# A transformer block in float32: feed-forward norms summed on DVE and rooted in token form, running square sums one tile late

## The diff under test

- In a feed-forward's head TensorE makes no square sums. DVE copies the first square to PSUM bank 6 and adds the other seven there; ScalarE copies the sum to SBUF (SUMF). TensorE takes token products from it behind block 1, ScalarE roots 128 x 8 values, DVE takes their reciprocal, TensorE spreads them behind block 2 (bank 7), and ScalarE copies them to FRSTD. The first unit of gate and up is taken out of ScalarE's loop, and in it the roundings of blocks 2 and 3 stand around the root. In the first feed-forward the eight squares come behind the eight HHI tiles and DVE's eight additions behind the eight HLO tiles.
- In the down products and the second block's output products DVE adds the square of the tile before, ahead of its wait for the current tile. The last tile's square isn't added to SQSUM: TensorE makes token products of SQSUM and, to other columns, of the square, and DVE adds the two (copy, addition, 128 x 8 or 128 x 12), before ScalarE's root.
- SQSUM and the square's slot are zeroed earlier, ahead of the loops.

```diff
--- before.py
+++ after.py
@@ -330,15 +330,32 @@
...
                 self.order = [(g, t) for t in range(KT) for g in range(len(groups))]
-                dve = ["rstd"] + [f"h{g}_{t}" for g, t in self.order[:2]]
+                dve = ["first", "both", "rstd"] + [f"h{g}_{t}" for g, t in self.order[:2]]
                 for k_, (g, t) in enumerate(self.order):
...
-        def token_sums(pe, blocks, out):
+        def token_sums(pe, blocks, out, src):
             for m, (g, b) in enumerate(blocks):
-                mm = pe.matmul(out[:, 2 * m:2 * m + 2], SQSUM[g][:, b * P:(b + 1) * P], ones[:, 0:2], start=True, stop=True)
+                mm = pe.matmul(out[:, 2 * m:2 * m + 2], src[g][:, b * P:(b + 1) * P], ones[:, 0:2], start=True, stop=True)
             return mm
+        def late_sums(pe, st, blocks, out, before):
+            parts = [g for g, b in blocks if b == 0]
+            i = before.dve.times - 1
+            for g in parts:
+                pe.wait_ge(*before.dve.at(f"{'ab'[g]}1", i))
+            token_sums(pe, blocks, out, SQSUM)
+            for g in parts:
+                pe.wait_ge(*before.act.at(f"{'sc'[g]}q1", i))
+            token_sums(pe, blocks, out[:, 2 * KB:], [t[:, 1, :] for t in SQT]).then_inc(*st.pe.inc("sum"))
+        def both_sums(dve, st, w, out):
+            dve.wait_ge(*st.pe.at("sum"))
+            dve.tensor_copy(ROOTN[:, 0:w], out[:, 0:w]).then_inc(*st.dve.inc("first"))
+            dve.wait_ge(*st.dve.at("first"))
+            dve.tensor_tensor(ROOTN[:, 0:w], ROOTN[:, 0:w], out[:, 2 * KB:2 * KB + w], ALU.add).then_inc(*st.dve.inc("both"))
@@ -346,12 +363,13 @@
...
         def token_roots(act, blocks, sums):
+            sums = ROOTN if sums is None else sums
             return act.activation(ROOTN[:, 0:2 * len(blocks)], sums[:, 0:2 * len(blocks)], ACT.Sqrt, scale=1.0 / D, bias=EPS[:, 0:1])
-        def norm_tensor(pe, nm):
+        def norm_tensor(pe, nm, before):
             st = nm.st
+            late_sums(pe, st, nm.blocks, bank[3], before)
             st.enter(pe, "pe")
-            token_sums(pe, nm.blocks, bank[5]).then_inc(*st.pe.inc("sum"))
             pe.wait_ge(*st.dve.at("rstd"))
@@ -359,8 +377,8 @@
...
             st.enter(act, "act")
-            act.wait_ge(*st.pe.at("sum"))
-            token_roots(act, nm.blocks, bank[5]).then_inc(*st.act.inc("std"))
+            act.wait_ge(*st.dve.at("both"))
+            token_roots(act, nm.blocks, None).then_inc(*st.act.inc("std"))
             for k_, (g, t) in enumerate(nm.order):
@@ -375,6 +393,7 @@
...
             w = 2 * len(nm.blocks)
+            both_sums(dve, st, w, bank[3])
             dve.wait_ge(*st.act.at("std"))
@@ -407,13 +426,14 @@
...
                 self.gain, self.updates = norm_col, updates
-                self.pre = Stage(k, KT if updates else 0, [f"sum{t}" for t in range(KT)], [f"{n}{t}" for t in range(KT) for n in ("hi", "sq")] + ["std"],
-                                 [f"{n}{t}" for t in range(KT) for n in (["x"] if updates else []) + ["lo"]] + ["rstd"])
+                names = lambda *kinds: [f"{n}{t}" for t in range(KT) for n in kinds]
+                self.pre = Stage(k, KT if updates else 0, ("sum", "spread"), (names("hi", "sq") if updates else names("hi") + names("sq")) + ["copied", "table", "std", "rstd"],
+                                 (names("x", "lo", "add") if updates else names("lo") + names("add")) + ["root"])
                 self.up = Stage(k, 4, (), ("silu0", "hi0", "silu1", "hi1"), ("gate0", "up0", "mul0", "lo0", "gate1", "up1", "mul1", "lo1"), FT // 2)
...
                 self.down = Stage(k, self.nb, (), [f"{n}{z}" for z in range(2) for n in ("sq", "cq")[:len(self.parts)]],
-                                  [f"{n}{z}" for z in range(2) for n in ("x", "a", "b")[:1 + len(self.parts)]], FFN_OUT_LOOPS)
+                                  [f"{n}{z}" for z in range(2) for n in ("a", "b")[:len(self.parts)] + ("x",)], FFN_OUT_LOOPS)
@@ -423,7 +443,7 @@
...
         SILU = fa("SILU", [P, 2, T])
-        FSTD, FRSTD = fa("FSTD", [P, T]), fa("FRSTD", [P, T])
+        SUMF, FRSTD = fa("SUMF", [P, T]), fa("FRSTD", [P, T])
         upper = fa.at
@@ -431,12 +451,6 @@
...
         SQ4, HF = na("SQ4", [P, 4, T]), na("HF", [P, 4, T])
-        def square_sum(pe, f, t):
-            st = f.pre
-            pe.wait_ge(*st.act.at(f"sq{t}"))
-            pe.matmul(bank[7], ones, SQ4[:, t % 4, :], start=t == 0, stop=t == KT - 1).then_inc(*st.pe.inc(f"sum{t}"))
@@ -446,8 +460,12 @@
...
             act.activation(HHI[:, t, :], X[:, t, :], ACT.Copy, scale=col(f.gain, t)).then_inc(*st.act.inc(f"hi{t}"))
+        def squared_scalar(act, f, t):
+            st = f.pre
             if t >= 4:
-                act.wait_ge(*st.pe.at(f"sum{t - 4}"))
+                act.wait_ge(*st.dve.at(f"add{t - 4}"))
             act.activation(SQ4[:, t % 4, :], X[:, t, :], ACT.Square).then_inc(*st.act.inc(f"sq{t}"))
@@ -456,6 +474,18 @@
...
                                      op1=ALU.subtract).then_inc(*st.dve.inc(f"lo{t}"))
+        def added_vector(dve, f, t):
+            st = f.pre
+            dve.wait_ge(*st.act.at(f"sq{t}"))
+            if t:
+                dve.wait_ge(*st.dve.at(f"add{t - 1}"))
+                dve.tensor_tensor(bank[6], bank[6], SQ4[:, t % 4, :], ALU.add).then_inc(*st.dve.inc(f"add{t}"))
+            else:
+                dve.tensor_copy(bank[6], SQ4[:, 0, :]).then_inc(*st.dve.inc("add0"))
+        TOKENS = [(0, b) for b in range(BLOCKS)]
@@ -471,17 +501,20 @@
...
-                if t and not f.updates:
-                    square_sum(pe, f, t - 1)
                 pe.wait_ge(*pre.dve.at(f"lo{t}"))
...
                     lambda t: HLO[:, t, :], WHOLE, first_ready).then_inc(k.blocks_used, 1)
-            square_sum(pe, f, KT - 1)
             for q in range(1, 4):
...
                         lambda t: HLO[:, t, :], WHOLE).then_inc(k.blocks_used, 1)
+                if q == 1:
+                    pe.wait_ge(*pre.act.at("copied"))
+                    token_sums(pe, TOKENS, bank[5], [SUMF]).then_inc(*pre.pe.inc("sum"))
+                if q == 2:
+                    pe.wait_ge(*pre.dve.at("root"))
+                    spread_roots(pe, TOKENS).then_inc(*pre.pe.inc("spread"))
             with pe.Fori(1, FT // 2) as i:
@@ -506,28 +539,52 @@
...
                 a = "ab"[c]
-                act.wait_ge(*st.dve.before(f"{a}{n}", i))
+                act.wait_ge(*(st.dve.at(f"{a}0", i) if n else st.dve.before(f"{a}1", i)))
                 act.activation(SQT[c][:, n, :], x[:, i * 2 + n, :], ACT.Square).then_inc(*st.act.inc(f"{'sc'[c]}q{n}"))
+        def no_squares(dve, n):
+            for c in range(n):
+                dve.memset(SQSUM[c][:, :], 0.0)
+                ins = dve.memset(SQT[c][:, 1, :], 0.0)
+            return ins
...
             for c in range(len(parts)):
-                dve.wait_ge(*st.act.at(f"{'sc'[c]}q{n}", i))
-                dve.tensor_tensor(SQSUM[c][:, :], SQSUM[c][:, :], SQT[c][:, n, :], ALU.add).then_inc(*st.dve.inc(f"{'ab'[c]}{n}"))
+                if n:
+                    dve.wait_ge(*st.act.at(f"{'sc'[c]}q0", i))
+                else:
+                    dve.wait_ge(*st.act.before(f"{'sc'[c]}q1", i))
+                dve.wait_ge(*(st.dve.at(f"{'ab'[c]}0", i) if n else st.dve.before(f"{'ab'[c]}1", i)))
+                dve.tensor_tensor(SQSUM[c][:, :], SQSUM[c][:, :], SQT[c][:, 1 - n, :], ALU.add).then_inc(*st.dve.inc(f"{'ab'[c]}{n}"))
...
             st, pre = f.up, f.pre
-            act.wait_ge(*pre.pe.at(f"sum{KT - 1}"))
-            act.activation(FSTD[:, :], bank[7], ACT.Sqrt, scale=1.0 / D, bias=EPS[:, 0:1]).then_inc(*pre.act.inc("std"))
-            with act.Fori(0, FT // 2) as i:
-                for n in range(2):
+            def unit(n, i, head=()):
+                if not head:
                     block_out(act, st.b0 + 2 * n, i, 4)
                     round_block(act, st.b0 + 2 * n + 2, i, 4)
+                act.wait_ge(*st.dve.at(f"gate{n}", i))
+                act.activation(SILU[:, n, :], bank[2 * n], ACT.Silu).then_inc(*st.act.inc(f"silu{n}"))
+                if not head:
+                    round_block(act, st.b0 + 2 * n + 3, i, 4)
+                act.wait_ge(*st.dve.at(f"mul{n}", i))
+                act.activation(GHI[:, i * 2 + n, :], bank[2 * n + 1], ACT.Copy).then_inc(*st.act.inc(f"hi{n}"))
+            block_out(act, st.b0)
+            round_block(act, st.b0 + 2)
+            act.wait_ge(*pre.dve.at(f"add{KT - 1}"))
+            act.activation(SUMF[:, :], bank[6], ACT.Copy).then_inc(*pre.act.inc("copied"))
+            act.activation(ROOTN[:, 2 * KB:], EPS[:, 0:2], ACT.Sqrt).then_inc(*pre.act.inc("table"))
+            act.wait_ge(*pre.pe.at("sum"))
+            token_roots(act, TOKENS, bank[5]).then_inc(*pre.act.inc("std"))
+            round_block(act, st.b0 + 3)
+            act.wait_ge(*pre.pe.at("spread"))
+            act.activation(FRSTD[:, :], bank[7], ACT.Copy).then_inc(*pre.act.inc("rstd"))
```

(53 more changed lines are left out.)

## The computation

```python
def rms_norm(x, g):
    xf = x.astype(jnp.float32)
    y = xf * lax.rsqrt(jnp.mean(xf * xf, axis=-1, keepdims=True) + RMS_EPS)
    return y.astype(x.dtype) * g

def swiglu(h, w_in, w_out):
    gate, up = _split_last(h @ w_in, (D_FF, D_FF))
    return (jax.nn.silu(gate) * up) @ w_out
...
def first_block(x, ffn1_norm, ffn1_w_in, ...
        x = x + 0.5 * swiglu(rms_norm(x, ffn1_norm[l]), ffn1_w_in[l], ffn1_w_out[l])
        h = rms_norm(x, mix_norm[l])
...
        merged = g_a * (y_a @ w_proj_rwkv[l]) + g_b * (y_b @ w_proj_attn[l])
        x = x + merged @ w_out[l]
        x = x + 0.5 * swiglu(rms_norm(x, ffn2_norm[l]), ffn2_w_in[l], ffn2_w_out[l])
    return x
...
    for l in range(DEPTH_2):
        x, ctx = hybrid_layer(
...
    return rms_norm_2(x, final_norm_w)
```

## Baseline

| what | value |
|---|---|
| time, median of 3 runs (2711.44 to 2714.48) | 2713.34 us |
| time of the profiled execution | 2713.71 us |
| its span | 2711.9 us |
| mean granted TensorE clock (share of full) | 0.974 |
| TensorE busy, of the span | 94% |
| DVE / ScalarE / GpSimd busy | 46% / 41% / 30% |
| TensorE busy from 24 to 60 us / from 60 to 260 us | 35.96 of 36 / 200 of 200 us |
| TensorE's wait for WLO in the first feed-forward's head, at 31.30 us | 0.47 us |
| granted clock from 394 to 400 us / from 400 to 404 us / from 406 to 408 us | 0.55 / 0.50 / 1.00 |
| spread of four token blocks at 396.42 us (8 matmul records) | 2.07 us |
| reciprocal on 128 x 512 (twice) | 3.35 us |
| table load / silu / GHI copy / rounding of a block on ScalarE | 1.28 / 0.60 / 0.60 / 1.06 us |
| DVE product with a PSUM operand, 128 x 512 | 0.70 us |
| WLO of a block on GpSimd | 2.40 us |
| SQX ends before the mix norm / SQCTX ends before layer 2's norm | 391.65 / 2300.98 us |

### Its profile

How to read it: one execution, slowest core, us unless ns; L and a number is a source line. 1 busy time by engine, 2 the same in 40 slices (tenths; PEclk the granted TensorE clock), 3 DMA queues, 4 the chain that set the end, 5 groups by cost and what they waited for, 6 DMA issues and landing times.

```text
span 2711.9 us, 50491 instructions
## 1 busy us (share of the span) xinstructions
PE 2539.5 (94%) x19698; PEld 2038.6 (75%) x19698; DVE 1255.3 (46%) x1975; ACT 1104.8 (41%) x1876; POOL 807.8 (30%) x342
## 2 busy tenths in 40 slices
PE   8999989999999999898999999989988989888997
PEld 6888877878787887776878888868776668666676
DVE  3222133445353537344342222236765774576675
ACT  4444224434343434544334443233246652335662
POOL 3444433323333233212434444422221002133002
PEclk9999999999999999998999999989999999899999
DMA  4333332222222222111333323321110001122002
GB/s 136 93 93 93 102 92 82 72 78 71 79 64 80 62 88 78 55 39 48 108 112 93 93 93 95 106 62 48 54 54 24 2 1 61 40 62 73 21 2 70
DMA packets 52007, 188.51 MB, mean 70 GB/s; under 512 B 5760, under 2 KB 6016, under 8 KB 51712
## 3 DMA queue, kind: packets, MB, share of 16 engines
q1 hardware_dynamic: 50688, 181.74, 22.0%
q10 hardware_dynamic: 1152, 4.26, 0.5%
HBM read 183.88 MB, written 2.10 MB: 69 GB/s over the span
## 4 chain that ended last, share of the span: by engine, by line
issue 72%; POOL 14%; PE 10%; DVE 2%; ACT 1%; POOLq 1%; DMA 0%; DVEq 0%; SPq 0%; ACTq 0%
POOL WLO L2499 14%; PE psum L312 2%; PE psum L314 2%; PE psum L313 2%; PE psum L2261 1%; PE psum L2240 1%; PE psum L2276 1%; PE psum L2246 0%; DVE MX L2331 0%; DVE RN L1964 0%; POOLq L2496 0%; ACT PX L2298 0%; PE psum L2077 0%; PE psum L1880 0%; POOLq L2498 0%
## 5 line engine op out<-in xcount | busy, mean ns | idle before, releaser
L2499 POOL TENSOR_TENSOR WLO<-RAW,WHI 128x1024 fp32r<-128x1024 f32 x334 | 802.7, 2404 | 1873.6 <-ACT WHI L300 1873.5
L300 ACT ACTIVATE WHI<-RAW 128x1024 fp32r<-128x1024 f32 x336 | 356.1, 1060 | 1022.8 <-PE psum L314 715.9
L312 PE MATMUL psum<-HHI,WHI 128*128 128x512 f32 x872 | 354.2, 406 | 15.9 <-DVE HLO L457 10.5
L313 PE MATMUL psum<-HLO,WHI 128*128 128x512 f32 x872 | 346.6, 397 | 0.0
L314 PE MATMUL psum<-HHI,WLO 128*128 128x512 f32 x872 | 346.5, 397 | 0.0
L312 PE MATMUL psum<-H2HI,WHI 128*128 128x512 f32 (+1 forms) x536 | 199.7, 373 | 23.8 <-DVE CIN L1999 9.5
L312 PEld LDWEIGHTS psum<-HHI,WHI 128*128 128x128 f32 x872 | 165.0, 189 | 60.4 <-issue 19.9
L313 PEld LDWEIGHTS psum<-HLO,WHI 128*128 128x128 f32 x872 | 165.1, 189 | 42.6 <-issue 3.9
L314 PEld LDWEIGHTS psum<-HHI,WLO 128*128 128x128 f32 x872 | 165.0, 189 | 39.9
L313 PE MATMUL psum<-H2LO,WHI 128*128 128x512 f32 (+1 forms) x536 | 192.7, 359 | 0.0
L314 PE MATMUL psum<-H2HI,WLO 128*128 128x512 f32 (+1 forms) x536 | 192.3, 359 | 0.0
(11 more groups left out here) (401 smaller groups left out, 5038.7 us busy)
## 6 DMA issues: line engine op xcount, KB each, us to landing
RAW<-in_wstream SPq DMA_DIRECT2D x336, 512.0 KB, 3.6
X<-in_xT SPq DMA_DIRECT2D x8, 256.0 KB, 6.2
out_T<-OUT SPq DMA_DIRECT2D x4, 512.0 KB, 2.7
W3S<-in_lora ACTq DMA_DIRECT2D x5, 384.0 KB, 3.1
XC<-in_ctxT ACTq DMA_DIRECT2D x1, 1024.0 KB, 7.3
TRIG<-in_trig ACTq DMA_DIRECT2D x1, 960.0 KB, 9.2
FCC<-in_first SPq DMA_DIRECT2D x1, 576.0 KB, 8.0
LVL<-in_levels SPq DMA_DIRECT2D x1, 384.0 KB, 8.4
```

The source lines that it names most:

```text
L300: act.activation(WHI[:, q % 2, :], RAW[:, q % 2, :], ACT.Copy).then_inc(rounded, 1)
L312: pe.matmul(out, tile_of(WHI, slot, u), hi(kt), start=first and last[0], stop=False)
L313: pe.matmul(out, tile_of(WHI, slot, u), lo(kt), start=False, stop=False)
L2499: pool.tensor_tensor(WLO[:, s, :], RAW[:, s, :], WHI[:, s, :].bitcast(F32), ALU.subtract)\
```

## Measured

| | before | changed |
|---|---|---|
| time, median | 2713.34 us | 2699.89 us |
| range of its runs | 2711.44 to 2716.73 | 2698.97 to 2702.88 |
| span of the profiled execution | 2711.9 us | 2699.2 us |
| mean granted clock | 0.974 | 0.975 |

What follows compares the result with a forecast made beforehand. TensorE was taken to set the time, busy for almost all of both feed-forwards. Heads 3.0 + 2.0 and tails 10.3 made 15.3 us, taken as 14.3 for possible lower-clock token products: 2699 us, between 2691 and 2706.

Steps and rivals of the forecast that it cites:

- Tails: Four norm tails, where TensorE waits for a chain of DVE, TensorE and ScalarE: 10.3 us sooner in all.
- mix 2.2: Before the mix norm: root straight from the square, at 393.5 instead of 395.76, 2.2 us sooner.
- layers 3.5 and 3.5: Two norms with six context blocks: root 1.4 + 0.6 us after 2300.98 instead of at 2306.62, 3.5 us each.
- final 1.1: Final norm: no slow addition there, only 0.69 us, so a gain of 1.1 us.
- Heads, gross: Feed-forward heads: each of eight tiles loses a square sum on TensorE, 0.86 us a tile, 6.9 us in all.
- Where the token products stand: Feed-forward heads: added token products on TensorE cost an estimated 1.1 us at full clock.
- the wait for WLO: Feed-forward head: TensorE's 0.5 us wait for WLO is given back.
- The spread: Feed-forward heads: the added spread on TensorE costs an estimated 1.3 us at full clock.
- Heads, net: Feed-forward heads after added costs: about 2 us gained in the first, 3.0 us in the second.
- the wait before block 4: Feed-forward heads: block 4 is rounded late, behind root's copy, table load, silu, product and GHI; TensorE idles about 2 us.
- half-clock products and for DVE's eight late additions: First feed-forward head: half-clock matmuls and eight DVE additions behind all HLO leave a gain of about 2 us.
- the case against it: Both heads' idle stretches pass 4 us, clock halves, costing some 10 us; tails give 2 each: 2709 us, same 0.07.

## Afterwards

### Why the prediction was right in its total and wrong in its heads

The main cause of the 13.4 us (2713.34 to 2699.89) is the shorter chain in three norm tails (mix and the two layers). The square sums that TensorE no longer makes are 13.8 us, but the new heads give most of that back. With the new tails alone the kernel went from 2715.07 to 2705.80 us, 9.3 us (95% interval 6 to 12); with the new heads alone to 2710.72, 4.4 us (1 to 8). The two sum to 13.6. As these intervals overlap, the order of the two rests on the stages in the traces: those three tails are 8.4 us shorter, the end 1.5, and the heads 3.1.

**Tails: forecast 10.3 us (mix 2.2, layers 3.5 and 3.5, final 1.1).** Between the last product ahead of a norm and the first behind it, the traces show 1.8, 3.2 and 3.4 us less, and 1.5 at the end: 9.9; a second trace of the same kernel gave 1.9, 2.9, 3.4 and 1.5. Over six traces with the new tails the three times are 8.3 to 9.5, 10.9 to 11.4 and 10.8 us; over two traces with the old ones 11.2 to 11.6, 14.3 and 14.2. For these three norms the step was right, and by its mechanism: a DVE addition of 2.34 us (2.17 us ahead of layer 2) with both operands in SBUF stood between the last square and the token products, beside GpSimd's work on WLO, while the same addition took 0.69 us in the final norm, where GpSimd was idle. The section "SBUF: two separate sides" of the Trainium skill's page "SBUF — State Buffer" says that such a DVE operation with two SBUF inputs and a GpSimd operation that reads SBUF lock each other out for a whole instruction. By that rule the trace agrees: 2.34 beside 0.69 us, and DVE's operations with one operand in PSUM took 0.69 to 0.70 us also beside GpSimd, as the up product at 38.36 us, in the middle of WLO. In the tail of layer 2 the token products start 2.7 us sooner behind the last square, as the additions (and a small DVE step behind them that TensorE waited for) are out of the chain; 1.2 us more come from their running at full clock (1.5 instead of 2.7 us), and the two small DVE operations take 0.5 back. The forecast's own terms add up to 2.4 us for mix and 3.6 for a layer; it stated 2.2 and 3.5 without saying why. The mix tail (1.8 instead of 2.2) missed by the token products of the last square: 1.68 us, not 1.1, since the clock fell while they ran (0.58 from 392 to 394 us); with the new tails alone they took 1.05 us at full clock, and the tail gave 2.4.

**The final norm's 1.1 us were met by the clock.** Its root did start 1.1 us sooner behind the last product (3.81 instead of 4.90 us), but 0.8 us of that is the lower clock, at which the old token products happened to run: 1.84 us. In the kernel with the new heads and the old tails they took 1.02 us, the root started 4.10 us behind the last product, and the end took 14.88 us, 1.2 less than before, with no change to it. At equal clock the new chain gives 0.3 us here; with the new tails alone the end gave 0.75. The forecast took the full-clock time for the new products and left the half-clock time in the old chain; the term was right by luck. The rest of the 1.5 us is the spread, 1.66 instead of 2.08 us, by the clock too.

**Heads, gross: forecast 0.86 us for each of 16 square sums.** Right. Against before, equal products start 0.86 us earlier with every tile, 6.9 us in all, in both heads. Where the token products stand, 0.6 us of this go, and the wait for WLO of 0.5 us, which was there before, is gone: so they cost the forecast 1.1 us. The spread costs 0.8 us, less than the forecast 1.3.

**Heads, net: forecast 2.0 and 3.0 us.** Wrong above all in one term, the price of the wait before block 4. Its idle time was forecast at 2 us and is 1.87 and 1.86 us, for the forecast reason: ScalarE rounds block 4 only behind the root's copy, a table load, silu and GHI. What was left out is what comes behind: the granted clock fell (0.65 from 40.2 to 42 us, 0.50 from 42 to 44), and block 4 took 7.25 instead of 5.60 us. With the start 2.1 us later the wait costs 3.8 us where the clock falls. The second head gave 1.5 us instead of 3.0. The first, read without the new wait ahead of the down blocks (below), gave 1.6 us in the trace where the clock fell and 3.2 in the one where it stayed, around the forecast 2.0. It met that by two errors: the missing price, and 1 us that was taken off for half-clock products and for DVE's eight late additions and did not show, as 6.9 us were gained by the last tile here too. The prediction had the falling clock, but only as the case against it, and only if the idle stretches grew past 4 us; 1.87 us was enough. Two runs separate the two parts. With two useless products on TensorE in the idle stretch block 4 started as late as before (40.07 beside 40.19 us) and took 5.70 us at full clock, so some 1.6 of the 3.8 us were the clock. That kernel as a whole was slower, for a reason that stays open (last section). With block 4 rounded ahead of silu both parts went: the two feed-forwards took 3.4 and 3.8 us less than in the changed kernel.

**The clock after a short idle stretch isn't fixed by the program.** The same 1.86 or 1.87 us in the first head was followed by a granted clock of 0.50, for 3.4 us, in one trace of the changed kernel and of 1.00 in another, and of 1.00 in the kernel with the heads alone; in the second head it was followed by 0.50 in all three traces. The Trainium skill's page "TensorE: Matmul & The Clock Gate", section "What's actually happening", says that recent activity of the array sets the clock and that its observation runs freely beside the kernel. The trace agrees with that: equal code, equal idle time, two outcomes.

**Missed altogether: a wait of TensorE ahead of the first down block of the first feed-forward.** TensorE waits there for a count of DVE's steps taken from the pass before. With the old order (x, a) the count for the first pass fell on DVE's gate product of the last unit; with the new order (a, x) it falls one step later, on the up product, which can start only when TensorE's last up block is out. That costs 0.9 us of idle time and 1.0 us of lag. With block 4 rounded early alone the wait stayed at 0.9 us. With one more counted DVE step per pass beside it, the wait was gone and the feed-forward's last product started 4.6 us sooner; that kernel took 2692.92 us beside 2702.32 of the changed one on the same chip. In the second feed-forward, whose passes have three steps instead of two for each tile, the count falls early enough, and no wait is there.

**Not the change's: up to 4.9 us of the first pair of traces.** The RWKV and attention stages, with equal code, were 4.9 us shorter in the changed kernel's first trace and 0.5 in its second. In the part of them that took 136.9 us before, the first trace had 11 us less at the lower clock; five other traces, the changed kernel's second among them, took 136.8 to 137.4 us, and the one with the two added products 138.5. Layer 2, with equal products, took 2.0 us more in both traces; the lower clock lasted 27.3 us in it instead of 20.6, and as long in the kernel with the old tails. That the forecast of 2699 came so near 2699.89 is partly luck: by the first trace the tails gave 9.9 us (the clock's part in the final norm included), the heads 3.1 less 1.0 for the new wait (forecast 5.0), and the rest came from stages and a first product's start that the change doesn't touch. The interval of the gain is 9.5 to 16 us, as wide as these terms, and the changed kernel measured again gained 10.0 us (2712.36 to 2702.32).

### What to carry to other kernels

Price a new idle stretch of TensorE twice: for itself, and for the block behind it at half clock: here 1.9 us of idle time cost 3.8 where the clock fell. When the order of an engine's counted steps changes, look at every wait that reaches back over a loop's first pass: it may land on a later step of the stage before. Take a chain's last addition of two SBUF operands off DVE where GpSimd works beside it: summing the last piece where it is consumed was worth 1.8 to 3.4 us in three norms, and 0.3 us at equal clock in the one where GpSimd was idle. And read the clock on both sides before a gain in a short chain is put down to the change.

### What was not expected of the hardware

- A granted clock of 0.50 behind only 1.87 us of idle time, in some traces and not in others.
- 42 fewer table loads of 1.28 us on ScalarE, which the change didn't aim at: with the first unit taken out of the loop, the loads at the rounding and at silu fell from 30 and 22 to 8 and 2, and ScalarE's busy time from 1104.8 to 1050.1 us. It comes with the heads: 1050.2 us with them alone, 1105.2 us with the tails alone. Between 45 and 255 us the lag of TensorE against before did not move by it, since ScalarE was not what TensorE waited for. The page "ScalarE activation tables: per-element evaluation and per-set limits" of the Trainium skill, section "Table sets in the compiler and the runtime", says that the compiler's back end places the table loads per block. The counts agree with that, but no run took the unit out of the loop alone.
- With two products added in the feed-forward heads the kernel took 2709.64 us and gained 5.4 us, where the changed kernel gained 13.4 and 10.0. Its trace has waits for issue of 2.5 and 2.7 us in the RWKV loop. The link is not shown, and such waits differ between two traces of equal code: none beside the first pass's 2.2 us in the changed kernel's first trace, two of 1.6 us in its second.
